# Grouped attention's heads h and h+3 made neighbours in the unit list, their scores issued together

## The chip, the core and the metric

The kernel runs on one core of a Trainium2 chip. The metric is the device time of one execution in microseconds. The core's engines each run their own instruction stream in order and meet at semaphores: TensorE (PE, with its weight loads shown apart as PEld), VectorE (DVE), ScalarE (ACT), GpSimd (POOL), and SyncE (SP), which issues the loads of weights.

## What is computed

A two-layer diffusion-transformer block over 256 context tokens and 256 latent tokens, width 1024, all in float32. Each layer has a mixer with three kinds of heads, and then a feed-forward part: dense in layer 0, eight experts with the best two of them taken in layer 1. Layer 1 computes its output for the latent tokens alone. Cut to what matters here:

```
def attend_blocked(q, k, v, scale):          # per block of 128 queries
    s = einsum('bhgqd,bhkd->bhgqk', qi, k) * scale
    p = softmax(s, axis=-1)
    o = einsum('bhgqk,bhkd->bhgqd', p, v)

# grouped attention: 6 query heads of 64, 2 key/value heads (heads 0-2 use the first, 3-5 the second)
# latent attention:  4 heads, 96 wide for the scores, 64 wide for the values
# memory heads (mLSTM): 4 heads of 96, run forward and backward:
    w   = exp(dmat - m_t) * einsum('bhtd,bhsd->bhts', qc, kc)
    num = a_inter * (q @ c_st) + w @ v
    den = a_inter * (q @ n_st) + sum(w)
    h   = num / max(abs(den), exp(-m_t))
```

The kernel computes a memory head as one masked score matrix over all tokens in place of the chunks, once per direction.

## The kernel before

Tokens lie in four tiles of 128: tiles 0 and 1 are context, 2 and 3 latent. The stages of a layer follow one another: norm, input projection, preparation (rotations, transposes), heads, output projection, norm, feed-forward. The change is in the stage of the heads, `heads` on TensorE, ScalarE and VectorE.

That stage works through a list of units, made by `mixer_units`. A unit is `("A", heads, tile)` for attention or `("M", (head,), tile)` for a memory head, on one tile of queries. On context tiles (256 keys) an attention unit holds two heads; on latent tiles (512 keys) it holds one, so that its scores fill one 512-column bank. Heads 0 to 5 are the grouped ones, 6 to 9 the latent ones. Layer 0 has 46 units (30 of attention, 16 of memory), layer 1 has 28 (20 and 8). Units are spoken of here by their place in this list, from 0. Memory units are spread through the attention units at an even rate.

TensorE's loop is a software pipeline over the list. In iteration i it issues the scores of unit i (`scores`), the transposes of the weights of unit i-2 (`turn`) and the values product of unit i-3 (`values`). At sixteen evenly spaced units of layer 0's list and eight of layer 1's a modulation step is added at the end of the iteration: a product of 512-column calls for the next modulation vectors (L842) or its transposition (L853); its weight tiles are the only large loads of this stage. At the first unit of memory head h, on tile 2, two more matmuls (L975) spread the decay rows of head h+1.

Banks are handed out by a plan written ahead: scores take banks 0, 1 and 2 in turn (unit i takes i modulo 3), turned weights 3 and 4, values 5 and 6, modulation and decay rows 7. A product waits until what its bank held has been taken out.

The other engines follow the same list. For an attention unit VectorE takes the row maximum (`row_max`, L1874) and ScalarE the exponentials (L1458), which also set the score bank free; ScalarE copies the turned weights (L1478), and VectorE scales the output (L1885, L1887). For a memory unit ScalarE makes two decay matrices (L1469 to L1472) from diagonals that GpSimd adds, VectorE multiplies them with the scores and sums (`weigh`, L1898 and L1900), and one iteration later, after the next unit's row maximum, combines both directions into the weights (`combine`, L1914 and L1915). `turn` of a memory unit waits for that.

The keys of grouped attention lie in `GT[:, 3]`: the first key head on partitions 0 to 63, the second on 64 to 127. The queries of heads h and h+3 share a column block, likewise on the lower and the upper 64 partitions. So the scores of a grouped head are a matmul over 64 partitions:

```
p = slice(64 * (h // 3), 64 * (h // 3) + 64)
mm = pe.matmul(to, GT[p, h % 3, rows], GT[p, 3, 0:nk], start=True, stop=True)
```

A float32 call of `matmul` stands in the trace as two matmul instructions with two weight loads; in the order rows below it is one.

Of the kernel before, what the change touches and what calls it, by code (L numbers as in the profile page):

```python
# [45 lines left out]
AH, AKV, AD = 6, 2, 64  # L46
LH, NOPE, ROPE = 4, 64, 32
# [63 lines left out]
def query_tiles(layer):  # L111
    return [0, 1, 2, 3] if layer == 0 else [2, 3]


def memory_tiles(layer):
    return [2, 3, 0, 1] if layer == 0 else [2, 3]


def decay_rows_for(layer, unit):

    first = unit[0] == "M" and unit[2] == memory_tiles(layer)[0]
    return unit[1][0] + 1 if first and unit[1][0] + 1 < MH else None


def mixer_units(layer):

    att = []
    for t in query_tiles(layer):
        together = [(0, 1), (4, 5), (2, 6), (3, 7), (8, 9)]
        att += [("A", hs, t) for hs in (together if t < 2 else [(h,) for h in range(AH + LH)])]  # L130
    mem = [("M", (h,), t) for h in range(MH) for t in memory_tiles(layer)]
    out, share = [], len(mem) / len(att)
    for i, u in enumerate(att):
        if math.floor(i * share) > math.floor((i - 1) * share):
            out.append(mem.pop(0))
        out.append(u)
    assert not mem
    return out


def ranks(layer):

    seen, out = {"A": 0, "M": 0}, []
    for u in mixer_units(layer):
        out.append(seen[u[0]])
        seen[u[0]] += 1
    return out
# [20 lines left out]
def modulation_steps(layer):  # L168

    units = mixer_units(layer)  # L170
    steps = [(quad, i, what) for quad in quads_in_heads(layer) for i in range(4) for what in ("mod", "modT")]
    return {units[(n + 1) * len(units) // (len(steps) + 1)]: step for n, step in enumerate(steps)}


def plan_banks():
# [8 lines left out]
    for L in range(DEPTH):  # L184
# [26 lines left out]
        for d in range(2):  # L211
            plan.add(("C", L, 0, d), 7)
        units = mixer_units(L)
        for i in range(len(units) + VALUES_AFTER):
            if i < len(units):
# [71 lines left out]
def build(nc, a, consts, out):  # L287
# [5 lines left out]
    with ExitStack() as ctx:  # L293
# [5 lines left out]
        def sem(name):  # L299
            if name not in sems:  # L300
                sems[name] = ctx.enter_context(nc.semaphore(name))
            return sems[name]
# [143 lines left out]
        def evacuated(eng, name):  # L446

            b, n = plan.at[name]
            eng.wait_ge(bank_free[b], n + 1)
# [215 lines left out]
        def keys(u):  # L665

            return 256 if u[2] < 2 else TOK
# [125 lines left out]
        def _(pe):  # L793
# [28 lines left out]
            def product(name):  # L822

                b, n = plan.at[name]
                if n:
                    pe.wait_ge(bank_free[b], n)
                return bank[b], bank_full[b]

            def keep_warm(before, times, n=512):


                o, _ = product(before)
                for _ in range(times):
                    pe.matmul(o[:, 0:n], ident, cst[:, 0:n], start=True, stop=True)  # L834

            def modulation(L, q, i):

                o, full = product(("mod", L, q, i))
                for half in range(2):
                    w = tile()  # L840
                    for k in range(4):
                        mm = pe.matmul(o[32 * k:32 * k + 32, :], cwide[:, 4 * half + k, :], w[:, k, :], start=half == 0, stop=half == 1)  # L842
                mm.then_inc(full, 1)

            def turn_modulation(L, q, rows, pieces=range(4)):

                for i in pieces:
                    evacuated(pe, ("mod", L, q, i))
                o, full = product(("modT", L, q, pieces[-1]))
                for n, i in enumerate(pieces):  # L850
                    for k in range(4):
                        at = 8 * n + 2 * k
                        mm = pe.matmul(o[:, at:at + 2], rows[:, i, k * P:(k + 1) * P], cst[:, C_QUADS:C_EARLY], start=True, stop=True)  # L853
                mm.then_inc(full, 1)
# [108 lines left out]
            def heads(L):  # L963
                keep_warm(("C", L, 0, 0), 3)
                for g in range(4):
                    evacuated(pe, ("gqaT", L, g))
                for g in range(8):
                    evacuated(pe, ("mlaH", L, g))
                pe.wait_ge(sem(f"qk_ready{L}"), 2)
                pe.wait_ge(sem(f"select_ready{L}"), 1)  # L970

                def decay_rows(h):
                    for d in range(2):
                        o, full = product(("C", L, h, d))
                        pe.matmul(o[:, :], SELECT[0:36, h * P:(h + 1) * P], CS[0:36, d, :], start=True, stop=True).then_inc(full, 1)  # L975

                def scores(i):
                    kind, hs, t = units[i]
                    nk, rows = keys(units[i]), slice(t * P, (t + 1) * P)
                    o, full = product(("S", L, units[i]))  # L980
                    for x, h in enumerate(hs):
                        to = o[:, x * nk:(x + 1) * nk]
                        if kind == "M":
                            mm = pe.matmul(to, QK[0:MD, h, rows], QK[0:MD, 4 + h, 0:nk], start=True, stop=True)  # L984
                        elif h < AH:
                            p = slice(64 * (h // 3), 64 * (h // 3) + 64)
                            mm = pe.matmul(to, GT[p, h % 3, rows], GT[p, 3, 0:nk], start=True, stop=True)  # L987
                        else:
                            mm = pe.matmul(to, MT[0:LQK, h - AH, rows], MT[0:LQK, 4 + h - AH, 0:nk], start=True, stop=True)  # L989
                    mm.then_inc(full, 1)  # L990

                def turn(i):
                    if units[i][0] == "A":
                        evacuated(pe, ("S", L, units[i]))
                    else:
                        pe.wait_ge(sem(f"weights_ready{L}"), rank[i] + 1)
                    o, full = product(("T", L, units[i]))
                    for b in range(len(units[i][1]) * keys(units[i]) // P):
                        mm = pe.transpose(o[:, b * P:(b + 1) * P], PA[:, i % 2, b * P:(b + 1) * P], ident)  # L999
                    mm.then_inc(full, 1)  # L1000

                def values(i):
                    kind, hs, t = units[i]
                    evacuated(pe, ("T", L, units[i]))
                    o, full = product(("O", L, units[i]))
                    nb = keys(units[i]) // P
                    for x, h in enumerate(hs):
                        for b in range(nb):
                            if kind == "M":
                                v, n = PMV[:, b, h * MD:(h + 1) * MD], MD  # L1010
                            elif h < AH:
                                v, n = PAVCQ[:, b, 64 * (h // 3):64 * (h // 3) + 64], 64
                            else:
                                v, n = VM[:, b, h - AH, :], 64
                            at = (x * nb + b) * P
                            mm = pe.matmul(o[:, x * n:(x + 1) * n], PT[i % 2][:, at:at + P], v, start=b == 0, stop=b == nb - 1)  # L1016
                    mm.then_inc(full, 1)

                units, rank, steps = mixer_units(L), ranks(L), modulation_steps(L)
                decay_rows(0)  # L1020
                for i in range(len(units) + VALUES_AFTER):
                    if i < len(units):
                        scores(i)
                        if decay_rows_for(L, units[i]):
                            decay_rows(decay_rows_for(L, units[i]))
                    if 0 <= i - TURN_AFTER < len(units):
                        turn(i - TURN_AFTER)
                    if 0 <= i - VALUES_AFTER:
                        values(i - VALUES_AFTER)
                    if i < len(units) and units[i] in steps:  # L1030
                        quad, k, what = steps[units[i]]
                        if what == "mod":
                            modulation(*quad, k)
                        else:
                            turn_modulation(*quad, MODROW["heads"], [k])
# [1150 lines left out]
```

## Time and profile before

| | us |
|---|---|
| median of 3 runs (2289.88 to 2293.57) | 2290.88 |
| the profiled execution | 2289.95 |
| its span | 2288.2 |
| TensorE busy | 2197.9 (96%) |
| VectorE busy | 1463.0 (64%) |
| ScalarE busy | 1213.1 (53%) |
| heads of layer 0 | about 229 to 370 |
| heads of layer 1 | about 1098 to 1197 |

The trace calls a grouped head's scores L987, a latent head's L989 and a memory head's L984; L999 is `turn`, L1016 is `values`. The start of one operation to the start of the next on TensorE is what it costs there; the durations printed include the way through the array, which the next one overlaps.

### The profile page before, as it was taken

Reading aid. Unit: us, or ns where it says so; the run is one execution under the profiler, and the core shown is the slowest. Engines: PE = TensorE matmul, PEld = TensorE weight load, DVE = VectorE, ACT = ScalarE, POOL = GpSimd, SP = SyncE. Lnnn points to the kernel's source line nnn. Section 1 sums busy time; section 2 is a strip of 40 time slices with the busy share of each in tenths; the row PEclk is TensorE's granted clock in tenths of the full one; section 3 lists DMA queues with packets and bytes.
Section 4 is the critical chain, followed back from the end, with each engine's and each line's share of the span. In section 5 each row is a group of like instructions: output and inputs, shape, how many; then the busy total and the mean of one; then the engine's idle time right before and its main releaser. Section 6 shows DMA issues by size and latency. Waiting matters only on the chain.

```text
span 2288.2 us, 28378 instructions
## 1 busy us (share of the span) xinstructions
PE 2197.9 (96%) x10529; PEld 1744.5 (76%) x10529; DVE 1463.0 (64%) x1659; ACT 1213.1 (53%) x1256; POOL 35.6 (2%) x81
## 2 busy tenths in 40 slices
PE   6999998899999999999997999999999999999997
PEld 3795666688888888796566887878888888878786
DVE  2346455633333343637355788888888988889886
ACT  3252555323222322443353777777777777777774
POOL 1000110000000000000000000000000000000000
PEclk7999899999999999999798999999999999999999
DMA  8234333222223221144133799999999999999994
GB/s 303 86 125 159 111 114 108 93 92 92 92 100 102 92 78 41 59 138 177 37 111 111 280 369 331 362 333 356 344 355 348 350 359 338 369 330 366 328 360 158
DMA packets 246723, 483.63 MB, mean 211 GB/s; under 512 B 7895, under 2 KB 21005, under 8 KB 246653
## 3 DMA queue, kind: packets, MB, share of 16 engines
q1 hardware_dynamic: 245056, 478.84, 59.2%
q10 hardware_dynamic: 972, 2.33, 0.3%
q0 software_dynamic: 624, 1.56, 0.3%
q8 instruction: 41, 0.67, 0.1%
q14 instruction: 30, 0.24, 0.0%
HBM read 481.64 MB, written 1.05 MB: 211 GB/s over the span
## 4 chain that ended last, share of the span: by engine, by line
PE 89%; DVE 5%; ACT 3%; issue 2%; DMA 1%; SPq 0%; POOL 0%; DVEq 0%; ACTq 0%; POOLq 0%
PE bank L818 24%; PE bank L820 24%; PE bank L819 24%; PE bank L1016 3%; PE bank L842 2%; PE bank L999 2%; PE bank L987 1%; DMA ring<-in_mod_w 1%; PE bank L834 1%; PE bank L1142 1%; PE bank L853 1%; PE bank L1170 1%; PE bank L989 1%; PE bank L1135 1%; PE bank L984 1%
## 5 line engine op out<-in xcount | busy, mean ns | idle before, releaser
L597 DVE TENSOR_TENSOR W2L<-ring,W2H 128x2048 fp32r<-128x2048 f32 x126 | 288.6, 2290 | 119.7 <-ACT W2H L592 119.7
L597 DVE TENSOR_TENSOR W0L<-ring,W0H 128x2048 fp32r<-128x2048 f32 x126 | 288.8, 2292 | 111.4 <-ACT W0H L592 111.4
L597 DVE TENSOR_TENSOR W1L<-ring,W1H 128x2048 fp32r<-128x2048 f32 x126 | 288.5, 2289 | 95.2 <-ACT W1H L592 95.2
L592 ACT ACTIVATE W2H<-ring 128x2048 fp32r<-128x2048 f32 x126 | 241.7, 1918 | 160.3 <-PE bank L820 154.0
L592 ACT ACTIVATE W1H<-ring 128x2048 fp32r<-128x2048 f32 x126 | 241.7, 1919 | 121.5 <-PE bank L820 121.5
L592 ACT ACTIVATE W0H<-ring 128x2048 fp32r<-128x2048 f32 x126 | 241.7, 1918 | 52.1 <-PE bank L820 52.0
L818 PE MATMUL bank<-W1H,TH 128*128 128x512 f32 x560 | 222.3, 397 | 7.4 <-DVE TL L2086 7.4
L818 PE MATMUL bank<-W2H,TH 128*128 128x512 f32 x560 | 225.1, 402 | 0.0
L820 PE MATMUL bank<-W2H,TL 128*128 128x512 f32 x560 | 218.3, 390 | 0.0
L820 PE MATMUL bank<-W1H,TL 128*128 128x512 f32 x560 | 218.2, 390 | 0.0
L819 PE MATMUL bank<-W2L,TH 128*128 128x512 f32 x560 | 218.2, 390 | 0.0
L819 PE MATMUL bank<-W1L,TH 128*128 128x512 f32 x560 | 218.1, 390 | 0.0
L818 PE MATMUL bank<-W0H,TH 128*128 128x512 f32 x448 | 179.1, 400 | 0.4 <-DVE TL L2064 0.4
L820 PE MATMUL bank<-W0H,TL 128*128 128x512 f32 x448 | 174.9, 390 | 0.0
L819 PE MATMUL bank<-W0L,TH 128*128 128x512 f32 x448 | 174.2, 389 | 0.0
L818 PEld LDWEIGHTS bank<-W1H,TH 128*128 128x128 f32 x560 | 105.1, 188 | 32.5 <-DVE W2L L597 8.9
L819 PEld LDWEIGHTS bank<-W2L,TH 128*128 128x128 f32 x560 | 105.2, 188 | 25.1 <-issue 3.8
L818 PEld LDWEIGHTS bank<-W2H,TH 128*128 128x128 f32 x560 | 105.2, 188 | 25.1 <-issue 3.9
L819 PEld LDWEIGHTS bank<-W1L,TH 128*128 128x128 f32 x560 | 105.2, 188 | 22.7 <-issue 1.4
L820 PEld LDWEIGHTS bank<-W2H,TL 128*128 128x128 f32 x560 | 105.1, 188 | 22.0
L820 PEld LDWEIGHTS bank<-W1H,TL 128*128 128x128 f32 x560 | 105.1, 188 | 22.0
L820 PEld LDWEIGHTS bank<-W0H,TL 128*128 128x128 f32 x448 | 84.1, 188 | 18.2
(331 smaller groups left out, 3959.4 us busy)
## 6 DMA issues: line engine op xcount, KB each, us to landing
ring<-in_moe_wg SPq DMA_DIRECT2D x112, 1024.0 KB, 6.5
ring<-in_moe_wu SPq DMA_DIRECT2D x112, 1024.0 KB, 6.8
ring<-in_moe_wd SPq DMA_DIRECT2D x112, 1024.0 KB, 6.8
ring<-in_mod_w SPq DMA_DIRECT2D x48, 1024.0 KB, 7.1
ring<-in_ffn_wg SPq DMA_DIRECT2D x14, 1024.0 KB, 5.0
ring<-in_ffn_wu SPq DMA_DIRECT2D x14, 1024.0 KB, 5.0
ring<-in_ffn_wd SPq DMA_DIRECT2D x14, 1024.0 KB, 5.0
ring<-in_w_in SPq DMA_DIRECT2D x16, 768.0 KB, 4.4
```

Source lines behind the costliest of these rows:

```text
L592: act.activation(hi, raw, ACT.Copy).then_inc(split_hi, 1)
L597: dve.tensor_tensor(lo, raw, hi.bitcast(F32), ALU.subtract).then_inc(split_lo, 1)
L818: pe.matmul(o, x[0], w[0], start=start, stop=False)
L819: pe.matmul(o, x[0], w[1], start=False, stop=False)
L820: return pe.matmul(o, x[1], w[0], start=False, stop=stop)
L834: pe.matmul(o[:, 0:n], ident, cst[:, 0:n], start=True, stop=True)
L842: mm = pe.matmul(o[32 * k:32 * k + 32, :], cwide[:, 4 * half + k, :], w[:, k, :], start=half == 0, stop=half == 1)
L853: mm = pe.matmul(o[:, at:at + 2], rows[:, i, k * P:(k + 1) * P], cst[:, C_QUADS:C_EARLY], start=True, stop=True)
L984: mm = pe.matmul(to, QK[0:MD, h, rows], QK[0:MD, 4 + h, 0:nk], start=True, stop=True)
L987: mm = pe.matmul(to, GT[p, h % 3, rows], GT[p, 3, 0:nk], start=True, stop=True)
L999: mm = pe.transpose(o[:, b * P:(b + 1) * P], PA[:, i % 2, b * P:(b + 1) * P], ident)
L1016: mm = pe.matmul(o[:, x * n:(x + 1) * n], PT[i % 2][:, at:at + P], v, start=b == 0, stop=b == nb - 1)
```

## The change

The list is now made from groups. On tiles 2 and 3 the grouped heads come as three groups of two units, h and h+3; every other unit is a group of its own. A memory unit goes in only between groups. So the order of attention units on such a tile is 0, 3, 1, 4, 2, 5, 6, 7, 8, 9. And TensorE issues the scores of the second unit of such a pair right after those of the first, in the first's iteration; in the second's own iteration no scores stand. The units' banks and what the other engines do for a unit stay as they were; these follow the new list.

```diff
-    att = []
+    groups = []
     for t in query_tiles(layer):
-        together = [(0, 1), (4, 5), (2, 6), (3, 7), (8, 9)]
-        att += [("A", hs, t) for hs in (together if t < 2 else [(h,) for h in range(AH + LH)])]
+        if t < 2:
+            groups += [[("A", hs, t)] for hs in ((0, 1), (4, 5), (2, 6), (3, 7), (8, 9))]
+        else:
+            groups += [[("A", (h,), t), ("A", (h + 3,), t)] for h in range(3)] + [[("A", (h,), t)] for h in range(AH, AH + LH)]
     mem = [("M", (h,), t) for h in range(MH) for t in memory_tiles(layer)]
-    out, share = [], len(mem) / len(att)
-    for i, u in enumerate(att):
-        if math.floor(i * share) > math.floor((i - 1) * share):
+    out, share, due = [], len(mem) / sum(len(g) for g in groups), 1
+    for g in groups:
+        if mem and due >= 1:
             out.append(mem.pop(0))
-        out.append(u)
+            due -= 1
+        out += g
+        due += share * len(g)
     assert not mem
     return out
+
+
+def side_by_side(a, b):
+
+    return a[0] == b[0] == "A" and a[1][0] < 3 and b[1] == (a[1][0] + 3,) and a[2] == b[2] >= 2
...
                     if i < len(units):
-                        scores(i)
+                        if not i or not side_by_side(units[i - 1], units[i]):
+                            scores(i)
+                        if i + 1 < len(units) and side_by_side(units[i], units[i + 1]):
+                            scores(i + 1)
                         if decay_rows_for(L, units[i]):
                             decay_rows(decay_rows_for(L, units[i]))
```

TensorE in layer 0, units 22 to 25, before: heads 4 of tile 2 (L987), the memory unit M2 on tile 2 (L984) with its two decay-row matmuls (L975), head 5 (L987) with a modulation product (L842), head 6 (L989).

```order
L987 MATMUL bank1<-mix 128x512
L999 MATMUL bank3<-cst,hT 128x128 x4
L1016 MATMUL bank5<-mix 128x64 x4
L984 MATMUL bank2<-mix 128x512
L975 MATMUL bank7<-CS,SELECT_63 128x512 x2
L999 MATMUL bank4<-cst,hT 128x128 x2
L1016 MATMUL bank6<-mix,hT 128x64 x4
L987 MATMUL bank0<-mix 128x512
L999 MATMUL bank3<-cst,hT 128x128 x4
L1016 MATMUL bank5<-mix 128x96 x2
L842 MATMUL bank7<-ring,cwide 32x512 x8
L989 MATMUL bank1<-bigB 128x512
```

The same place in the changed kernel, whose lines are numbered 9 higher in `scores` and the other helpers of TensorE: heads 2 and 5 of tile 2 (L996 twice), then M2 (L993) with its decay rows (L984) and the modulation product (L851), then head 6 (L998).

```order
L996 MATMUL bank1<-mix 128x512
L996 MATMUL bank2<-mix 128x512
L1008 MATMUL bank3<-cst,hT 128x128 x4
L1025 MATMUL bank5<-mix 128x64 x4
L1008 MATMUL bank4<-cst,hT 128x128 x2
L1025 MATMUL bank6<-mix,hT 128x64 x4
L993 MATMUL bank0<-mix 128x512
L984 MATMUL bank7<-CS,SELECT_63 128x512 x2
L1008 MATMUL bank3<-cst,hT 128x128 x4
L1025 MATMUL bank5<-mix 128x96 x2
L851 MATMUL bank7<-ring,cwide 32x512 x8
L998 MATMUL bank1<-bigB 128x512
```

The second score of the pair stands ahead of two turns and a values product which it followed; between the two turns there is no score; and the memory unit with its decay rows stands one place later, in the iteration of the modulation product.

TensorE in layer 1, units 6 to 9, before: head 4 (L987) with a modulation transposition (L853), memory unit M1 (L984) with its decay rows (L975), head 5 (L987), head 6 (L989) with a modulation product (L842).

```order
L987 MATMUL bank0<-mix 128x512
L999 MATMUL bank3<-cst,hT 128x128 x4
L1016 MATMUL bank5<-mix 128x64 x4
L853 MATMUL bank7<-cst,scr 128x2 x4
L984 MATMUL bank1<-mix 128x512
L975 MATMUL bank7<-CS,SELECT_63 128x512 x2
L999 MATMUL bank4<-cst,hT 128x128 x4
L1016 MATMUL bank6<-mix,hT 128x96 x4
L987 MATMUL bank2<-mix 128x512
L999 MATMUL bank3<-cst,hT 128x128 x4
L1016 MATMUL bank5<-mix 128x64 x4
L989 MATMUL bank0<-bigB 128x512
```

In the changed kernel: heads 2 and 5 (L996 twice) with the transposition (L862), M1 (L993) with its decay rows (L984), head 6 (L998).

```order
L996 MATMUL bank0<-mix 128x512
L996 MATMUL bank1<-mix 128x512
L1008 MATMUL bank3<-cst,hT 128x128 x4
L1025 MATMUL bank5<-mix 128x64 x4
L862 MATMUL bank7<-cst,scr 128x2 x4
L1008 MATMUL bank4<-cst,hT 128x128 x4
L1025 MATMUL bank6<-mix,hT 128x64 x4
L993 MATMUL bank2<-mix 128x512
L984 MATMUL bank7<-CS,SELECT_63 128x512 x2
L1008 MATMUL bank3<-cst,hT 128x128 x4
L1025 MATMUL bank5<-mix 128x96 x4
L998 MATMUL bank0<-bigB 128x512
```

The memory unit is unit 8 in place of 7, and one grouped head fewer stands between its decay rows and head 6, behind whose values the modulation product follows.

Over both layers there are twelve such pairs: units 16 and 17, 19 and 20, 22 and 23, 31 and 32, 34 and 35, 37 and 38 in layer 0; 1 and 2, 3 and 4, 6 and 7, 15 and 16, 17 and 18, 20 and 21 in layer 1. A memory unit stands right ahead of those that begin at 16, 19, 22, 34 and 37 in layer 0 and at 1, 6, 15 and 20 in layer 1. Modulation steps stay at the same places of the list.

## Rows read from the trace of the kernel before

**Rows 1.** The page: granted TensorE clock in 40 slices; chain that ended last.

```profile
PEclk7999899999999999999798999999999999999999
...
PE 89%; DVE 5%; ACT 3%; issue 2%; DMA 1%; SPq 0%; POOL 0%; DVEq 0%; ACTq 0%; POOLq 0%
```

**Rows 2.** Busy times in a stretch, in us: engines, clock, DMA share, GB/s.

```profile
312.00:366.00 54.00, 54.00 (x360) 37.95 (x356) 32.67 (x116) 30.64 (x73) 5.10 (x15) 1.00 0.44 157
```

**Rows 3.** TensorE in time order: start, us, line, operation, tiles, shape, count.

```profile
340.95 1.12 PE L987 MATMUL bank<-mix 64*128 64x512 f32 x2
342.00 0.66 PE L999 MATMUL bank<-cst,hT 128*128 128x128 f32 x4
342.50 1.00 PE L1016 MATMUL bank<-mix 128*128 128x64 f32 x8
343.43 1.12 PE L987 MATMUL bank<-mix 64*128 64x512 f32 x2
```

**Rows 4.** The same, around latent heads.

```profile
357.39 1.05 PE L989 MATMUL bank<-bigB 96*128 96x512 f32 x2
358.28 0.60 PE L999 MATMUL bank<-cst,hT 128*128 128x128 f32 x4
358.72 1.00 PE L1016 MATMUL bank<-mix 128*128 128x64 f32 x8
359.56 1.08 PE L989 MATMUL bank<-bigB 96*128 96x512 f32 x2
```

**Rows 5.** The same, a modulation product and what follows.

```profile
353.69 1.92 PE L842 MATMUL bank<-ring,cwide 128*32 128x512 f32 x16
355.55 0.70 PE L984 MATMUL bank<-mix 96*128 96x256 f32 x2
```

**Rows 6.** The same, layer 1's first attention scores and first turn.

```profile
1104.35 3.61 PE L987 MATMUL bank<-mix 64*128 64x512 f32 x4
...
1108.16 1.12 PE L999 MATMUL bank<-cst,hT 128*128 128x128 f32 x4 [0.20 <-DVE hT L1915]
```

**Rows 7.** All engines in time order: a score, memory weights (L1915), exponential's end.

```profile
291.94 1.12 PE L987 MATMUL bank<-mix 64*128 64x512 f32 x2
...
294.08 0.35 DVE L1915 SCALAR_TENSOR_TENSOR hT<-hT,small 128x128 f32<-128x128 f32 x1
...
332.58 1.12 PE L987 MATMUL bank<-mix 64*128 64x512 f32 x2
...
334.73 0.48 DVE L1915 SCALAR_TENSOR_TENSOR hT<-hT,small 128x256 f32<-128x256 f32 x1
...
1119.79 1.12 PE L987 MATMUL bank<-mix 64*128 64x512 f32 x2
...
1122.07 0.75 DVE L1915 SCALAR_TENSOR_TENSOR hT<-hT,small 128x512 f32<-128x512 f32 x1
...
1122.60 0.20 ACT L1458 ACTIVATION_READ_ACCUMULATOR hT<-bank,small 128x1 f32 x1
```

**Rows 8.** TensorE around falls of its clock, then busy times in two stretches.

```profile
303.41 0.49 PE L975 MATMUL bank<-CS,SELECT 36*128 36x512 f32 x1 [0.69 <-ACT spare L1449]
...
305.04 2.07 PE L987 MATMUL bank<-mix 64*128 64x512 f32 x2
307.05 1.11 PE L999 MATMUL bank<-cst,hT 128*128 128x128 f32 x4
...
308.89 3.35 PE L842 MATMUL bank<-ring,cwide 128*32 128x512 f32 x16
...
1131.15 2.07 PE L987 MATMUL bank<-mix 64*128 64x512 f32 x2
...
1135.66 2.02 PE L989 MATMUL bank<-bigB 96*128 96x512 f32 x2
...
1127.60:1144.70 17.10, 16.97 (x59) 10.11 (x60) 4.09 (x14) 4.63 (x11) 0.00 (x0) 0.50 0.00 1
1192.20:1197.10 4.90, 4.90 (x45) 4.88 (x45) 2.41 (x9) 3.43 (x6) 0.00 (x0) 1.00 0.01 3
```

## The prediction

> **What bounds the kernel now.** I read the page first: TensorE is busy through the whole span, and the chain that ended last is 89% TensorE [rows 1]. Almost all of that is in the feed-forward and expert stages, which the change does not touch. So I went to the two attention-and-memory stages, 229 to 370 us (layer 0) and 1098 to 1197 us (layer 1), and read first the busy time in a stretch and then TensorE's instructions in order of time. In the second half of layer 0's stage TensorE is busy 54.00 us of 54.00, VectorE 32.67 and ScalarE 30.64 [rows 2]. There the reader is to see that TensorE sets the pace; every other engine has about 40% to spare, and each microsecond taken from TensorE's row of work shows in the end, until another engine is late.
>
> One grouped head on a late query tile costs TensorE 2.48 us (340.95 to 343.43): scores 1.05, turning the weights 0.50, values 0.93 [rows 3]. A latent head costs 2.17 (357.39 to 359.56): 0.89, 0.44, 0.84 [rows 4]. Both stream 512 columns in two instructions. What differs is that the grouped head's scores contract over 64 rows, not 96. So a 64-row score costs 0.16 us more before the next operation starts and about 0.09 more before it starts itself (the values ahead of it take 0.93, not 0.84); the turn behind it has 0.05 more.
>
> **The change, part by part.** Twelve pairs (three on each of query tiles 2 and 3, in both layers) have their two score matmuls back to back, the first reading partitions 0 to 63 and the second 64 to 127, each into its own bank. Nothing is added or removed; numbers of instructions on all engines stay.
>
> *The overlap.* The trace of before has no two 64-row matmuls on different halves next to each other, so the price is bounded. From below: both run at once and the pair takes one score, 1.05. From above: they run one behind the other, and only the switches between them go: 0.25 a pair. I leave open that alternating halves costs such a switch again, which would make the gain nil; I know no row by which it would cost more than now, where every score pays both switches. The nearest row is the modulation product: four calls on four groups of 32 columns of the array, each of 512 columns, twice over. It shows 16 instructions of 512 columns that occupy 353.69 to 355.55, 1.86 us, or 0.116 each [rows 5], while a score's two occupy 1.05. Four calls on separate parts of the array thus run at once, although each has two instructions that must follow one another. I take this for the two row halves also, and for a pair 1.06. Two units then take 0.09 + 1.06 + 0.49 + 0.84 + 0.44 + 0.84 = 3.76 us in place of 2 x 2.48 = 4.96: 1.20 saved.
>
> The Trainium skill, in "TensorE: Matmul & The Clock Gate", Part 3, says that matmuls start and end strictly in program order. If a call's two instructions stand together, only the second of the first head and the first of the second head could overlap; that is a rival below. The modulation row speaks against it: 16 instructions in such an order would need nine steps of some 0.43 us, 3.9 us, and took 1.86. The same part's table gives 3.07 times for four row groups where 4 would be ideal. As an estimate from that page a pair would take 2.10 / (2 x 0.77) = 1.37 us and the sum below would be about 9 us in place of 12.6; the column groups of this trace show no such loss.
>
> *How many count.* Layer 0: six pairs, 6 x 1.20 = 7.2. In layer 1 the first pair (units 1 and 2) lies in the stage's start: its two scores begin at 1104.35, and the turn of the memory unit ahead starts only at 1108.16, released by VectorE's weights [rows 6]. These wait for the row maximum of the first score, which comes no sooner: 0 saved. The second pair falls where the clock is at half, where a score takes 2.01 (305.04 to 307.05 [rows 8]): 2.0 saved. The other four: 4.8. In all 14.0 us.
>
> *What is late next.* In the iteration of a pair's second half no score stands ahead of the turn. The turn of the unit before the pair comes 1.06 + 0.49 + 0.84 = 2.39 us after the pair's start, where it was about 3.5. If that unit is a memory unit, its weights are made by VectorE after the row maximum of the pair's first head. Measured from that score's start, they end at 2.49 for tile 0 (291.94 to 294.43), 2.63 for tile 1 (332.58 to 335.21) and 3.03 for tile 3 (1119.79 to 1122.82) [rows 7]; add 0.05 for the turn to start. Stalls: 0.15, 0.29 and 0.69. Nine pairs follow a memory unit. The first in layer 1 is counted above; on four others a modulation step of 0.9 us or more stands between the values and the turn and covers it. Left are layer 0's units 18 (tile 0), 21 and 33 (tile 1) and layer 1's unit 19 (tile 3): 0.15 + 0.29 + 0.29 + 0.69 = 1.4 us lost. Queued behind the waiting turn are only values and the next scores, so the cost is that and no more.
>
> *The bank wait.* The second score now waits for the bank of the unit two before it, in front of that unit's turn. The turn waits for the very same release, so it is no new wait but one 1.05 us earlier. ScalarE's exponentials end 3.01 us after their score's start (1119.79 to 1122.80) [rows 7], and two units earlier means at least 3.7 us even where pairs follow each other: hidden, with 0.7 to spare. Memory units moved by one place bring their decays, diagonals and scores with them; they stay two or more units apart, as before. SyncE's loads wait for modulation steps, which keep their places in the list, and on GpSimd the order is the same.
>
> *The clock.* In the stretches that the change reorders TensorE falls twice to 1.2 GHz, half, after the pair of decay-row matmuls, between which TensorE idles 0.69 us, and comes back after the next modulation product: 305.04 to 308.89 runs at half ahead of the product, and 1127.60 to 1144.70 is at 0.50 [rows 8]. After the change layer 0's third such memory unit (M2, tile 2) is unit 24, in the iteration of a modulation product, where it was 23; layer 1's second is unit 8 where it was 7, with the product at 9. So one iteration less runs at half: 3.85 - 2.4 = 1.4 us in layer 0, and 4.51 - 2.48 = 2.0 in layer 1 (1131.15 to 1135.66 [rows 8]). That holds only if the clock falls at the same operations; I take half, 1.7.
>
> **Sum:** 14.0 - 1.4 + 1.7 = 14.3 us less than the profiled execution's own 2289.95 (span 2288.2 and 1.75 around it), so 2275.7; the median of the runs, 2290.88, is 0.9 above it, and I forecast 2276.6 for the median.
>
> **The rivals.** (a) *Half overlap*, by strict order of start: the pair takes three passes, 1.05 + 0.43 = 1.48; 0.78 saved a pair. Eleven pairs give some 9 (the one at half clock 1.2), less 0.7 of stalls with the clock's 1: about 2282. For it: a call is two instructions. Against: [rows 5]. (b) *No overlap*: 12 x 0.25 = 3.0, 2288; the change then doesn't do what it says. For it: no row shows row halves at once. (c) *VectorE becomes the bound around memory units*: the eight such pairs behind the start all stall by the tile-3 size, and the following iteration is late too, some 8 x 0.9 = 7 us lost: 2282. For it: VectorE's order puts weights behind a row maximum. Against: 40% of its time is free. (d) *The clock* (slower than before): iterations without scores are so thin that TensorE falls to 1.2 GHz behind pairs, and stays there until the next modulation product. A stay like 1127.6 to 1144.7 costs 8.5 us, so two more of them, against a gain of 12.6, decide the sign; with three, 2291 - 12.6 + 25.5 = about 2304. For it: two falls in these stages. Against: both follow an idle TensorE, and at 1192.20 to 1197.10 turns and values alone run for 4.9 us at 1.00 [rows 8].
>
> **How the numbers follow.** Forecast 0.62, half overlap 0.12, no overlap 0.08, VectorE 0.12, clock 0.06 (a third of which, with one fall, stays near no change). Less than 0.2%, 4.6 us, can't be told from no change. Faster: 0.62 + 0.12 + 0.12 and a little of the rest, 0.87. Same: 0.09. Slower: 0.04. The forecast's own spread is about 5 us: the clock's term from 0 to 3.4, pairs between 1.0 and 1.25, and the clock's falls in later stages, which shift with the phase. With half overlap and VectorE taken in, 2270 to 2286.
>
> **What would show it.** In the changed kernel's order of time: a score group of four instructions of 64 x 512 in 1.1 us of TensorE (1.5: half overlap; 2.0: none); the next turn 1.06 after the first start; turns behind a memory unit released by VectorE's weights with 0.1 to 0.7 us idle at four places and none elsewhere; the layer-0 stage about 8 us shorter and layer 1's 6 to 8; row maximum of the second head right behind that of the first. The forecast is wrong if the pair takes two scores, if TensorE's busy share in these stages drops below 90%, or if 0.50 stretches appear behind pairs.

## The result and the profile after

The changed kernel takes 2265.3 us, median of 4 runs (2263.03 to 2268.51), against 2290.38 (2288.67 to 2293.57) for the kernel before in the same series: a ratio of 0.989, with a 95% interval of 0.9873 to 0.9907. That is 25.1 us less. I had forecast 14.3 less, with a range down to 2270.0; the direction and the operations were right, the size and the range were not. A second series of the same kernel gave 2268.03 (ratio 0.9906, 0.9891 to 0.9921), so about 21 to 25 us is what the change brings.

The profiled execution took 2263.03 us; it is the fastest of the four. These rows of its page answer to the head of the page and to [rows 1] (TensorE's busy time, its granted clock in 40 slices):

```profile
span 2261.2 us, 28378 instructions
...
PE 2169.4 (96%) x10529; PEld 1732.1 (77%) x10529; DVE 1461.7 (65%) x1659; ACT 1212.0 (54%) x1256; POOL 35.5 (2%) x81
...
PEclk8999899999999999999898999999999999999999
```

The same number of instructions, and TensorE busy 28.5 us less: the gain is all on the engine that sets the pace.

Where it lies is told by the two heads stages, from the first decay-row matmul to the first matmul behind the last values product. Columns: length, busy us of TensorE, of its weight loads, of VectorE, ScalarE and GpSimd with counts, granted clock, DMA share, GB/s. The kernel before:

```profile
228.67:369.83 141.16, 134.80 (x817) 90.88 (x817) 74.65 (x260) 75.09 (x187) 13.60 (x40) 0.92 0.34 120
1098.55:1197.10 98.55, 94.24 (x497) 60.05 (x497) 45.97 (x144) 48.61 (x105) 6.79 (x20) 0.84 0.25 86
1197.10:1255.90 58.80, 45.92 (x214) 36.85 (x214) 35.72 (x74) 23.85 (x35) 1.81 (x1) 0.84 0.32 107
```

and the changed kernel:

```profile
227.68:360.51 132.83, 126.16 (x817) 87.97 (x817) 73.97 (x260) 75.19 (x187) 13.57 (x40) 0.94 0.37 127
1088.93:1173.13 84.20, 77.65 (x497) 53.03 (x497) 45.38 (x144) 48.45 (x105) 6.78 (x20) 0.94 0.29 101
1173.10:1229.00 55.90, 43.83 (x214) 35.24 (x213) 35.46 (x74) 23.54 (x35) 1.81 (x1) 0.88 0.33 113
```

Layer 0's heads are 8.3 us shorter, layer 1's 14.4, and the stretch between layer 1's heads and its experts 2.9; 1.3 us are in what lies ahead of the two stages. The reader is to look at the clock column. With two levels only, a mean of 0.84 says that TensorE ran 32% of the 98.55 us at 1.2 GHz, about 31 us; in the changed kernel 0.94 of 84.20 says 10. In layer 0 it is about 23 against 16. So some 27 us at half clock are gone from the heads. TensorE's work in them would have been up to 13.5 us shorter at full clock, so a good part of the gain is clock, not work. In the stretch behind layer 1's heads it is about 19 us against 13, which can make up to 2.7 of the 2.9 us there.

The changed kernel still has half clock at the start of each heads stage, about 10 us (in layer 1 it was 13.7 before), and one fall in layer 0, behind the decay rows of M1, where the kernel before has its fall at 270.9:

```profile
270.00:276.80 6.80, 6.80 (x31) 3.80 (x30) 1.87 (x4) 1.07 (x2) 0.00 (x0) 0.50 0.00 0
```

### The profile page after: what moved, and what is told of

Read it like the earlier page. It is cut to its first block, busy times and chain, and to the rows that moved or that the text cites. A ratio compares the mean times of both kernels' runs of the same rounds, so it can differ in the third digit from the quotient of the medians.

```text
span 2261.2 us, 28378 instructions
## 1 busy us (share of the span) xinstructions
PE 2169.4 (96%) x10529; PEld 1732.1 (77%) x10529; DVE 1461.7 (65%) x1659; ACT 1212.0 (54%) x1256; POOL 35.5 (2%) x81
## 3 DMA queue, kind: packets, MB, share of 16 engines
HBM read 481.64 MB, written 1.05 MB: 213 GB/s over the span
## 4 chain that ended last, share of the span: by engine, by line
PE 88%; DVE 5%; ACT 3%; issue 2%; DMA 1%; SPq 0%; POOL 0%; DVEq 0%; ACTq 0%; POOLq 0%
PE bank L827 24%; PE bank L829 24%; PE bank L828 24%; PE bank L1025 2%; PE bank L851 2%; PE bank L1008 2%; DMA ring<-in_mod_w 1%; PE bank L843 1%; PE bank L1154 1%; PE bank L862 1%; PE bank L1182 1%; PE bank L996 1%; PE bank L998 1%; PE bank L1147 1%; PE bank L993 1%
## 5 line engine op out<-in xcount | busy, mean ns | idle before, releaser
L606 DVE TENSOR_TENSOR W1L<-ring,W1H 128x2048 fp32r<-128x2048 f32 x126 | 288.5, 2290 | 95.1 <-ACT W1H L601 95.1
L828 PEld LDWEIGHTS bank<-W2L,TH 128*128 128x128 f32 x560 | 105.2, 188 | 25.1 <-issue 3.8
L827 PEld LDWEIGHTS bank<-W2H,TH 128*128 128x128 f32 x560 | 105.2, 188 | 25.1 <-issue 3.9
```

The source lines that it names most:

```text
L606: dve.tensor_tensor(lo, raw, hi.bitcast(F32), ALU.subtract).then_inc(split_lo, 1)
L827: pe.matmul(o, x[0], w[0], start=start, stop=False)
L828: pe.matmul(o, x[0], w[1], start=False, stop=False)
```

## What happened at a pair

The changed kernel's TensorE around the pair of units 19 and 20 of layer 0, which answers to [rows 3] (start, us, line, operation, tiles, shape, count):

```profile
289.91 1.13 PE L996 MATMUL bank<-mix 64*128 64x512 f32 x4
290.97 0.66 PE L1008 MATMUL bank<-cst,hT 128*128 128x128 f32 x4
291.46 1.00 PE L1025 MATMUL bank<-mix,hT 128*128 128x64 f32 x8
292.46 0.44 PE L1008 MATMUL bank<-cst,hT 128*128 128x128 f32 x2
```

Four score instructions of 512 columns occupy TensorE for 1.06 us, where two did for 1.05 [rows 3]. The trace starts two of the four at 289.91 and two at 290.44; the later two are those that report the products done. So the first instructions of both calls run together, and then the second ones, although the kernel issues both of the first call ahead of those of the second. The next turn should start 0.84 after the values (291.46), at 292.30; it starts at 292.46. This is the 0.15 us stall behind a memory unit on tile 0. The largest, behind layer 1's unit 19 (tile 3), with the releaser in brackets; TensorE and VectorE:

```profile
1148.79 1.13 PE L996 MATMUL bank<-mix 64*128 64x512 f32 x4
...
1149.95 0.69 DVE L1886 TENSOR_REDUCE small<-bank 128x1 f32<-128x512 f32 x1
...
1151.07 0.75 DVE L1927 SCALAR_TENSOR_TENSOR hT<-hT,small 128x512 f32<-128x512 f32 x1
...
1151.88 0.66 PE L1008 MATMUL bank<-cst,hT 128*128 128x128 f32 x4 [0.53 <-DVE hT L1927]
```

VectorE's row maximum for the pair's first head (L1886) stands ahead of the combination (L1927); that ends at 1151.82, and the turn, which could have started at 1151.19, starts 0.69 later.

And the place where the clock fell before. Layer 1's memory unit M1 with its decay rows, then head 6, in the changed kernel:

```profile
1116.24 0.49 PE L984 MATMUL bank<-CS,SELECT 36*128 36x512 f32 x1 [0.69 <-ACT spare L1461]
1116.67 0.66 PE L1008 MATMUL bank<-cst,hT 128*128 128x128 f32 x4
1117.16 1.03 PE L1025 MATMUL bank<-mix 128*128 128x96 f32 x8
1118.03 1.05 PE L998 MATMUL bank<-bigB 96*128 96x512 f32 x2
```

The head's scores take 0.89 (1118.03 to 1118.92), not 1.81 as at 1135.66 [rows 8]: the same idle time of 0.69 us stands there, and the clock did not fall. In layer 0 the product behind M2 takes 1.92 us at 303.38, not 3.35 [rows 8]. Both stretches run at full clock as a whole.

## Experiments

Two theories stand against each other. A: the overlap of the row halves gives some 12 us of work, and the rest is clock, which the order of the list saves: TensorE's idle time between the decay rows makes the clock fall, and in the new list it stands nearer to a modulation product. B: most comes from the list or from the earlier issue, whatever TensorE does with the halves. A third, that the clock's share is luck of phase, is tested beside them.

**The second score on the same half.**

```diff
-                            p = slice(64 * (h // 3), 64 * (h // 3) + 64)
+                            p = slice(0, 64) if t >= 2 else slice(64 * (h // 3), 64 * (h // 3) + 64)
```

> The changed kernel, but the scores of the second head of a pair read the lower 64 partitions like the first (on query tiles 2 and 3 heads 3 to 5 so use the wrong queries and keys). List, waits, instruction counts and early issue stay as in the changed kernel. Theory A (the two row halves run at once, which gives about 13 us; the other 12 of the 25 us come from TensorE's clock): a pair's four score instructions take about 2.0 us in place of 1.06, so 11 pairs cost 10 to 11 us more than in the changed kernel and the time is 2275 to 2278, if the clock's falls stay as there. Theory B (the gain comes from the list and the early issue, overlap or not): 2263 to 2268. Theory C (clock falls follow density of work): with more dense work even fewer stretches at half, 2270 to 2275.

Measured: 2283.41 us (2276.52 to 2283.88), ratio 0.9961 (0.9946 to 0.9975). The pair in this kernel:

```profile
291.87 1.98 PE L996 MATMUL bank<-mix 64*128 64x512 f32 x4
293.78 0.66 PE L1008 MATMUL bank<-cst,hT 128*128 128x128 f32 x4
```

1.91 us for the same four instructions on one half, 1.06 on two. On one half they start one after the other, at 291.87, 292.40, 292.83 and 293.26. So the overlap is what makes the pair cheap, not its early issue; for the pair, theory B falls. But 16 to 18 us (by the ratios and by the medians) lie between this and the changed kernel, and the time is above the 2275 to 2278 that theory A names. The granted clock in layer 1's heads is 0.86 of 96.1 us here, some 27 us at half clock in place of 10, which can cost up to 8.5. The trace has a fall behind the decay rows of unit 14, where the changed kernel has none:

```profile
1144.17 0.49 PE L984 MATMUL bank<-CS,SELECT 36*128 36x512 f32 x1 [0.69 <-ACT spare L1461]
...
1145.43 1.86 PE L1025 MATMUL bank<-mix 128*128 128x96 f32 x8
1147.22 3.78 PE L996 MATMUL bank<-mix 64*128 64x512 f32 x4
```

One run of the five took 7 us less than the other four (2276.52), about what a stay of such length costs; that it is this one is not shown, since that run has no trace.

**The list alone.**

```diff
-                        if not i or not side_by_side(units[i - 1], units[i]):
-                            scores(i)
-                        if i + 1 < len(units) and side_by_side(units[i], units[i + 1]):
-                            scores(i + 1)
+                        scores(i)
```

> The changed kernel's list of units, but each unit's scores in its own iteration, as before. Theory A: no overlap, so 13 us of the gain go; what the moved memory units bring by the clock (decay rows in or next to the iteration of a modulation product) stays: a clock share in the heads below that of before by 10 to 20 us of half clock; 2275 to 2285. Theory B (the list itself does nothing, the clock's gain comes with the pairs or by chance of phase): 2288 to 2292.

Measured: 2280.46 us, ratio 0.9953 (0.9937 to 0.997), 10.9 us less than before without any overlap. It lies in theory A's range. The clock in its heads is 0.94 and 0.91, against 0.92 and 0.84. In layer 1 it falls behind M1's decay rows, as before, but comes back soon:

```profile
1128.27 0.49 PE L984 MATMUL bank<-CS,SELECT 36*128 36x512 f32 x1 [0.69 <-ACT spare L1458]
...
1129.28 1.86 PE L1025 MATMUL bank<-mix 128*128 128x96 f32 x8
1130.94 1.82 PE L998 MATMUL bank<-bigB 96*128 96x512 f32 x2
1132.60 0.60 PE L1008 MATMUL bank<-cst,hT 128*128 128x128 f32 x4
```

A score at 1.66 (1130.94 to 1132.60) in place of 0.89: it is at half clock for some 3.4 us, where before it was 17, and the clock is back ahead of the next modulation product. In layer 0 there is a fall that neither the kernel before nor the changed one has:

```profile
338.21 1.00 PE L862 MATMUL bank<-cst,scr 128*128 128x2 f32 x8
339.15 1.12 PE L996 MATMUL bank<-mix 64*128 64x512 f32 x2
340.20 0.79 PE L1008 MATMUL bank<-cst,hT 128*128 128x128 f32 x4
...
340.60:347.40 6.80, 6.80 (x26) 5.35 (x25) 2.99 (x12) 3.26 (x7) 0.77 (x2) 0.50 0.05 18
```

The last row is of the busy time by stretch. No decay rows and no idle time over 0.2 us stand ahead of it; the last step that is not a unit's is the transposition of the modulation (L862). So the gap between decay rows is not the only thing behind which the clock falls. All the same, what I had called a side effect is worth nearly as much as the overlap.

**Is the clock's pattern chance?** The kernel before once more, and the kernel before with seven warming matmuls in place of three ahead of each heads stage (`keep_warm(("C", L, 0, 0), 7)`).

> The kernel before, unchanged, profiled once more. If falls of the clock are fixed by the order of the work, the half-clock stretches stand at the same operations again (at about 305 to 312 and 1128 to 1145 us). If the phase of the clock's own measurement against the program decides, some stand elsewhere or have another length, and the total at half clock differs by 5 us or more.

> The kernel before, with seven in place of three warming matmuls ahead of each heads stage: everything behind moves about 1.7 us later in each layer, where TensorE was waiting or warming anyway at most. If the order of the work fixes the falls: 3.4 us slower, 2293 to 2295, the long stay at half clock in layer 1 unchanged (17 us). If phase decides: the stay in layer 1 shortens or goes, time between 2283 and 2293, whatever the added work.

Measured: 2287.97 for the one run of the first; the second 2296.29 us (2292.44 to 2300.05), ratio 1.0024 (1.0014 to 1.0034), 4.9 us more than before where 3.4 were expected from the added matmuls. The heads of layer 1, first in the repeated kernel, then in the shifted one:

```profile
1093.80:1195.30 101.50, 97.18 (x498) 61.45 (x497) 45.97 (x144) 48.62 (x105) 6.78 (x20) 0.82 0.24 83
```

```profile
1104.60:1206.20 101.60, 97.29 (x497) 61.36 (x497) 45.98 (x144) 48.58 (x105) 6.79 (x20) 0.82 0.23 83
```

Layer 1 stays at 0.82 to 0.84 in three profiles of this order of work, with the long stay behind M1 in each. The repeated kernel has one fall fewer in layer 0 and one more in layer 1. So the order of the work sets the long stay, and single falls of 6.8 us come and go. The changed kernel was profiled twice as well (its second series stands further down): both profiles have the stage starts and the one fall behind M1's decay rows in layer 0, and no other in the heads.

**The idle time between the decay rows.** If it makes the clock fall, taking it away from the kernel before must give the clock's part by itself. The second decay-row matmul goes to the end of the iteration, at the four places behind the start of a stage, and ScalarE takes it out behind the turned weights. TensorE's side of the edit:

```diff
-                            decay_rows(decay_rows_for(L, units[i]))
+                            decay_rows(decay_rows_for(L, units[i]), (0,) if i else (0, 1))
                     if 0 <= i - TURN_AFTER < len(units):
                         turn(i - TURN_AFTER)
                     if 0 <= i - VALUES_AFTER:
                         values(i - VALUES_AFTER)
+                    if 0 < i < len(units) and decay_rows_for(L, units[i]):
+                        decay_rows(decay_rows_for(L, units[i]), (1,))
```

> The kernel before, but behind the first unit the second decay-row matmul stands at the end of its iteration (ScalarE takes it out after the turned weights), so TensorE does not idle 0.69 us between the two. If that idle time is what lets the clock fall in the heads (theory A): no fall at the three places where it fell behind decay rows (6.8, 6.8 and 17.1 us at half clock), the heads lose 24 to 31 us at half clock, 12 to 15 us, and four waits of 0.69 go, 2.8: 2273 to 2278. If the falls come from the thin work around (transposes, values products) (theory B): only the waits go, 2287 to 2289.

Measured: 2272.86 us, ratio 0.9924 (0.9903 to 0.9945): 17 us from a matmul moved at four places. Its heads, and the place in layer 0 at which the clock fell at 270.9 before:

```profile
228.90:361.30 132.40, 127.42 (x817) 87.70 (x817) 74.60 (x260) 74.91 (x187) 13.59 (x40) 0.96 0.36 128
1092.70:1180.80 88.10, 85.16 (x497) 55.34 (x497) 45.93 (x144) 48.55 (x105) 6.78 (x20) 0.92 0.27 96
```

```profile
267.99 0.50 PE L975 MATMUL bank<-CS,SELECT 36*128 36x512 f32 x1
...
269.43 0.49 PE L975 MATMUL bank<-CS,SELECT 36*128 36x512 f32 x1
...
271.96 1.93 PE L842 MATMUL bank<-ring,cwide 128*32 128x512 f32 x16
```

No wait, no fall: the falls behind decay rows are gone from both stages, and what is left at half clock in the heads is at their start. Theory A on the clock holds for these falls, with one reserve: the edit takes the idle time away and also puts a 512-column matmul elsewhere, and no run separates the two.

**The pairs with the clock's part taken out.** The same edit on the changed kernel, and on the changed list without joint issue:

> The changed kernel with the same edit. Its profile has one fall behind decay rows left, at 270.0 (6.8 us). Theory A: that fall goes, 3.4 us, and the four waits, 2.8: 2258 to 2261. Theory B: 2262 to 2264. If the phase of the clock decides more than either: anything from 2255 to 2275.

> The changed kernel's list with the decay rows apart, but each unit's scores in its own iteration. With no falls behind decay rows the list should then be worth nothing: 2271 to 2274, as the kernel before with the decay rows apart (2272.9), and the pairs' overlap alone is worth the difference to 2261.5, 10 to 12 us. If the list has a worth of its own beside the clock: below 2268.

Measured: 2261.53 us, ratio 0.9883 (0.9864 to 0.9902), with pairs; 2273.71, ratio 0.9933 (0.9919 to 0.9946), without, in another series. On the changed kernel the edit brought little: 0.9883 against 0.989 can't be told apart, and 2261.53 lies between the two expectations, although the one fall behind decay rows is gone from its profile. Without that idle time the list is worth nothing (2272.86 and 2273.71), and the pairs' joint issue is worth 0.005 of 2290, 11 to 12 us. The heads of the two, without pairs and with them:

```profile
229.20:363.60 134.40, 128.52 (x818) 88.05 (x817) 74.56 (x260) 75.07 (x187) 13.60 (x40) 0.96 0.36 126
1092.60:1181.90 89.30, 84.65 (x497) 55.07 (x497) 45.77 (x144) 48.70 (x105) 6.81 (x20) 0.92 0.28 95
```

```profile
228.60:357.20 128.60, 122.41 (x818) 86.16 (x817) 73.88 (x260) 74.99 (x187) 13.58 (x40) 0.96 0.37 132
1085.30:1168.50 83.20, 78.03 (x497) 53.65 (x497) 45.36 (x144) 48.45 (x105) 6.79 (x20) 0.94 0.29 102
```

The difference is 5.8 us in layer 0, at the same clock, and 6.1 in layer 1, where 0.92 against 0.94 is some 4 us less at half clock, so up to 2 of the 6.1 are clock. The work itself is thus 10 to 12 us.

**The stalls behind memory units.** VectorE combines a memory unit's weights ahead of the next unit's row maximum, in the changed kernel; it ran beside the changed kernel itself, unchanged:

```diff
-                    if i < len(units):
-                        (row_max if units[i][0] == "A" else weigh)(i)
                     if 0 < i <= len(units) and units[i - 1][0] == "M":
                         combine(i - 1)
+                    if i < len(units):
+                        (row_max if units[i][0] == "A" else weigh)(i)
```

> The changed kernel once more, unchanged, as the measure for the three that run with it. 2263 to 2268 if the gain of 25 us is no luck of one series; its profile shows the 10 us at half clock at the start of layer 1's heads and none behind decay rows there. If the clock's part is chance, the falls of before (13.7 and 17.1 us in layer 1) may be back and the time above 2270.

> The changed kernel, but VectorE combines a memory unit's weights ahead of the next unit's row maximum, not behind it. The four stalls behind memory units (0.16, 0.29, 0.29 and 0.69 us in the changed kernel's profile) are VectorE's order: all go, and layer 1's first turn comes some 1.5 us earlier. Theory of the stall: 1.4 plus up to 2 us less than the changed kernel, 2262 to 2264; the row maximum comes later by at most the combine, which scores of a pair cover. If the stall had another cause: they stay, and the time too, 2265.

Measured: 2268.03 us (2264.75 to 2269.53) unchanged, 2259.17 (2258.66 to 2259.95) with the combination first, ratio 0.9869 (0.9854 to 0.9884). The turns behind memory units no longer wait: units 19 and 20 of layer 0 again, which are to be laid beside the rows of the pair above, and layer 1's start.

```profile
291.56 1.13 PE L996 MATMUL bank<-mix 64*128 64x512 f32 x4
292.62 0.66 PE L1008 MATMUL bank<-cst,hT 128*128 128x128 f32 x4
293.12 1.00 PE L1025 MATMUL bank<-mix 128*128 128x64 f32 x8
293.96 0.39 PE L1008 MATMUL bank<-cst,hT 128*128 128x128 f32 x2
...
1090.75 2.49 PE L996 MATMUL bank<-mix 64*128 64x512 f32 x4
1093.17 1.11 PE L1008 MATMUL bank<-cst,hT 128*128 128x128 f32 x4
```

Values to turn is 0.84 now, and layer 1's first turn starts straight behind the scores. The cause of the stalls is shown. But the gain is 8.9 us where I expected 1.4 to 3.4. Its heads:

```profile
229.70:355.20 125.50, 120.84 (x818) 85.78 (x817) 73.77 (x260) 75.36 (x187) 13.60 (x40) 0.97 0.39 135
1085.50:1166.90 81.40, 76.83 (x498) 52.52 (x497) 45.58 (x144) 48.82 (x105) 6.80 (x20) 0.98 0.30 104
```

That is some 11 us at half clock in place of 26 in the changed kernel: the clock came along with the waits again, though how is not shown. The idle time of 0.69 us between decay rows still stands at all four places in this trace, and no fall follows any of them; what is left at half clock is at the starts of the stages. One stall stands in layer 1, of another kind: a values product waits 0.42 us for VectorE to have taken the output before (L1899).

**More pairs, and all together.** On the context tiles units (0, 1) and (3, 4), and (2, 6) and (5, 7), were paired, the calls of two units in turns (the edit of the list is shown; `scores` takes both units of a pair); once on the changed kernel and once with the decay rows apart. And the decay rows apart with the combination first:

```diff
-            groups += [[("A", hs, t)] for hs in ((0, 1), (4, 5), (2, 6), (3, 7), (8, 9))]
+            groups += [[("A", (0, 1), t), ("A", (3, 4), t)], [("A", (2, 6), t), ("A", (5, 7), t)], [("A", (8, 9), t)]]
```

> The changed kernel, and on the context tiles (256 keys) two-head units are paired too: heads 0 and 1 with 3 and 4, heads 2 and 6 with 5 and 7, the calls of the two units in turns so that neighbours read different halves (latent heads 6 and 7 read 96 partitions and don't overlap). Overlap theory: a 256-key score takes 0.53 us alone, so the first kind of pair saves two of them and 0.2 of switches, the second one of them: 1.2 + 0.6 a tile, 3.6 us over both tiles, less stalls behind memory units of 0.3 to 1: 2262 to 2264. If phases of the clock outweigh it: 2258 to 2272. No gain from overlap at 256 columns: 2265 to 2268.

> Both edits, context pairs and the decay rows apart, on the changed kernel. If the effects add: 3 us from the pairs and 3 to 6 from the decay rows, 2256 to 2260. If the clock's phase outweighs them: 2255 to 2270.

> The changed kernel with the decay rows apart and the combine first. If the effects add: 4 us from the first (as measured, 2261.5 against 2265.3) and 1.4 to 3.4 from the second, 2258 to 2260, the fastest so far. If the clock takes it back: 2261 to 2264.

Measured: 2263.79 us, ratio 0.9888 (0.9869 to 0.9907), with context pairs; 2263.55, ratio 0.9892 (0.9871 to 0.9912), with context pairs and the decay rows apart, where 2256 to 2260 was expected if the effects add. The overlap is there at 256 columns as well: in the kernel with context pairs alone, eight score instructions occupy 254.36 to 255.43, 1.07 us, where one unit's four take 1.06 (254.59 to 255.65) in the changed kernel:

```profile
248.08 0.66 PE L1010 MATMUL bank<-cst,hT 128*128 128x128 f32 x4 [0.32 <-DVE hT L1927]
...
254.36 1.13 PE L997 MATMUL bank<-mix 64*128 64x256 f32 x8
255.43 0.44 PE L1010 MATMUL bank<-cst,hT 128*128 128x128 f32 x2
```

but part of it goes into a new stall behind a memory unit (0.32 at 248.08), and no gain over the changed kernel (0.989) or over the one with the decay rows apart (0.9883) can be told: inconclusive for the time. The trace with context pairs and the decay rows apart has one fall behind a transposition of the modulation as well, with no idle time over 0.2 us ahead of it:

```profile
261.60 1.00 PE L862 MATMUL bank<-cst,scr 128*128 128x2 f32 x8
...
262.80:266.20 3.40, 3.40 (x12) 2.29 (x12) 1.83 (x7) 0.17 (x1) 0.00 (x0) 0.51 0.88 330
```

The decay rows apart with the combination first gave 2257.20 us (2255.97 to 2258.34), ratio 0.9859 (0.9844 to 0.9874). It is the fastest of all, 10.8 us below the changed kernel in the same series, and 2.0 below the one with the combination first alone.

## Why the prediction was off, point by point

- *TensorE sets the pace in the heads, all others have room*: right; its busy time fell and the stages became shorter by the same amount.
- *The pair takes 1.06 us*: right, 1.06. The rule of strict order in the Trainium skill ("TensorE: Matmul & The Clock Gate", Part 3), by which it would be 1.48, did not hold for these two-instruction float32 calls: they start in couples, at 289.91 and at 290.44. Nor was there the loss of the four-way packing in the same part, by which I had estimated 1.37.
- *No gain at layer 1's first pair*: right. From the stage's first matmul to the first turn it is 9.61 us before and 9.60 after.
- *Stalls of 0.15, 0.29, 0.29 and 0.69*: measured 0.16, 0.29, 0.29 and 0.69, by their cause too. Not seen: a few values products that start 0.1 to 0.2 late.
- *The bank wait is hidden*: no score of a pair waits in the trace of the changed kernel; the four instructions stand together at every pair looked at.
- *Sum of the work*, 14.0 less 1.4, 12.6 us: near, a little high. Measured with the decay rows apart it is 11 to 12, of which up to 2 may be clock. (Some 0.8 of the 14.0 was clock too: the pair priced at half clock.)
- *The stages*, forecast about 8 us shorter in layer 0 and 6 to 8 in layer 1: measured 8.3 and 14.4. The match in layer 0 is in part luck: up to 3.4 of the 8.3 are the fall behind M2 that was not there, where the term had 0.7 for it.
- *The clock*: this is the step that failed. I took the falls as given, counted only that one iteration fewer would run at half speed, 3.4 us, and then halved that to 1.7. Measured, it is about 11 us for the list without overlap, and 9 to 13 in the changed kernel (21 to 25 less the 12 of the work). The falls behind M2 in layer 0 and M1 in layer 1 did not become shorter, they were not there. Two parts of the clock the term did not count at all: the stay at the start of layer 1's heads became 3.4 us shorter, and about 5 us at half clock went from the stretch behind them. The term had bounds in the rows that I had read: all of 305.04 to 312 and of 1127.60 to 1144.70 at full clock, 3.4 + 8.5 = 11.9 us, where I took 1.7. I left its upper end out of the range; with it the range would have reached some 2266, 10.2 below the forecast, still just above the 2265.3 measured but below the 2268.03 of the second series.
- Of the rivals none came. The one on the clock looked for new falls behind pairs, without an idle TensorE; the changed kernel's heads have none, and the clock moved the other way. Falls without an idle TensorE exist, though: the two behind a transposition, at 340.6 and 262.8 in the traces above, each short.

What stays open: why the same idle time of 0.69 us is followed by a fall at one place and not at another (layer 1's unit 14: no fall in the changed kernel, one in the kernel whose pairs lie on one half). Behind the decay rows the fall went when the idle time went, in all five kernels with that edit. But with the combination first the idle time stood at four places and no fall followed, so it is not enough; and two falls stand behind no idle time over 0.2 us, so it is not needed in every case. The work around counts, and the runs don't give a rule.

## What to carry to other kernels

Two matmuls over 64 rows on different halves of the partitions, issued together into different banks, cost one; look for head pairs that already lie so. Where TensorE sets the pace and its granted clock in a stage is below 1, price every short wait of TensorE by the stretch at half clock that the trace shows behind it, and put the full loss into the range: moving the second decay-row matmul brought 17 us in the kernel before, and one VectorE step moved brought 9 in the changed kernel. Such gains don't add up: in the changed kernel, where most falls were gone already, the first of the two edits brought next to nothing by itself and 2 us behind the second. When work is taken out of the path, what was hidden behind it by less than that amount comes out at once; the four stalls could be read to 0.01 us from the rows of before.

## What the runs showed of the hardware

- Four 64-row instructions of 512 columns take 1.06 us on two halves and 1.91 on one; four calls of 256 columns on two halves 1.07. Two calls, each of two float32 instructions, overlap as a whole: their first instructions start together (289.91), then their second ones (290.44).
- An idle time of 0.69 us between two matmuls, amid turns and values products, was followed by 3 to 17 us at 1.2 GHz, at some places and not at others (at none of four with the combination first); with the decay rows apart and the context heads unpaired, the clock stayed at 2.4 GHz in both heads stages behind their starts. Two falls, of 6.8 and 3.4 us, stand behind a transposition of the modulation (eight 2-column instructions, 1.00 us) with no idle time over 0.2 us.
- Once at 1.2 GHz, TensorE stayed there over whole units of scores, turns and values, and in the profiles of the kernel before the long stay in layer 1 ended at a modulation product of 16 overlapping instructions; with the changed list alone it ended after 3.4 us without one.
